# Output projections of a four-layer trunk: sums of squares issued three groups behind, products only beside whole groups

**Profiler page.** How to read it: one execution, slowest core, us unless ns; L and a number is a source line. 1 busy time by engine, 2 the same in 40 slices (tenths; PEclk the granted TensorE clock), 3 DMA queues, 4 the chain that set the end, 5 groups by cost and what they waited for, 6 DMA issues and landing times.

```text
span 3444.5 us, 46312 instructions; the slowest of 8 cores (3440.7 to 3444.5 us)
## 1 busy us (share of the span) xinstructions
PE 3257.6 (95%) x16889; PEld 1581.6 (46%) x17210; DVE 1390.4 (40%) x2009; ACT 1202.7 (35%) x1790; POOL 291.7 (8%) x385
## 2 busy tenths in 40 slices
PE   6999999999999889999999898999999998999998
PEld 3444444444455434444445443444445554444443
DVE  4344431112667761111463445111145778511116
ACT  4666511001466641101246664110125665311013
POOL 2000000000022200000020000000001332000000
PEclk9999999999999999999999999999999999999999
DMA  5111032122022113122110110312211221131212
GB/s 140 20 20 25 14 64 48 26 44 40 16 35 36 30 26 62 35 38 44 26 22 8 32 31 14 65 32 45 37 22 28 41 35 32 25 65 30 46 25 98
DMA packets 42685, 131.09 MB, mean 38 GB/s; under 512 B 4416, under 2 KB 5120, under 8 KB 42464
## 3 DMA queue, kind: packets, MB, share of 16 engines
q0 software_dynamic: 33264, 110.67, 19.0%
q1 hardware_dynamic: 9200, 17.44, 1.6%
HBM read 230.17 MB, written 8.59 MB: 69 GB/s over the span
## 4 chain that ended last, share of the span: by engine, by line
PE 85%; DVE 5%; issue 4%; ACT 4%; DMA 1%; POOL 1%; DVEq 0%; ACTq 0%; another core or an unknown queue 0%; SPq 0%; POOLq 0%
PE ps L318 33%; PE ps L620 11%; PE ps L328 9%; PE ps L1075 7%; PE ps L513 6%; PE ps L483 5%; PE ps L1008 3%; PE ps L942 3%; PE ps L795 2%; PE ps L1124 2%; DVE xT_sb L488 1%; DVE hT_sb L420 1%; PE ps L863 1%; PE ps L360 1%; ACT U L990 1%
## 5 line engine op out<-in xcount | busy, mean ns | idle before, releaser
L318 PE MATMUL ps<-hT_sb,ring 128*128 128x512 bf16 x5144 | 1128.5, 379 | 12.3 <-ACT U L597 6.7
L318 PEld LDWEIGHTS ps<-hT_sb,ring 128*128 128x128 bf16 x5248 | 513.2, 98 | 626.8 <-issue 8.5
L597 ACT ACTIVATE U<-ps 128x2048 bf16<-128x2048 f32 x88 | 165.2, 1877 | 1371.4 <-PE ps L318 1371.3
L600 DVE TENSOR_TENSOR U<-U,ps 128x2048 bf16<-128x2048 bf16 x84 | 192.2, 2288 | 947.3 <-PE ps L318 923.0
L620 PE MATMUL ps<-U,ring 128*128 128x512 bf16 x1756 | 385.2, 379 | 1.8
L1075 PE MATMUL ps<-hT_sb,ring 128*128 128x512 bf16 x1504 | 353.2, 381 | 30.3 <-DVE U L1105 16.5
L990 ACT ACTIVATE U<-ps 128x512 bf16<-128x512 f32 (+3 forms) x640 | 304.2, 536 | 196.4 <-PE ps L946 106.4
L328 PE MATMUL ps<-hT_sb,ring 128*128 128x512 bf16 x1496 | 350.2, 379 | 4.3 <-DMA ring<-ab_qk 1.5
L620 PEld LDWEIGHTS ps<-U,ring 128*128 128x128 bf16 x1792 | 175.3, 98 | 211.5
L1008 PE MATMUL ps<-U 128*128 128x512 bf16 (+3 forms) x616 | 210.2, 345 | 32.6 <-ACT U L990 31.7
L1075 PEld LDWEIGHTS ps<-hT_sb,ring 128*128 128x128 bf16 x1536 | 145.8, 98 | 198.8 <-issue 45.2
(11 more groups left out here) (135 smaller groups left out, 2876.3 us busy)
## 6 DMA issues: line engine op xcount, KB each, us to landing
ring<-ffn_in POOLq DMA_DIRECT2D x88, 512.0 KB, 5.1
ring<-ffn_out POOLq DMA_DIRECT2D x16, 896.0 KB, 7.9
U<-ffn_out POOLq DMA_DIRECT2D x16, 512.0 KB, 12.9
yT<-xT_sb SPq DMA_DIRECT2D x16, 512.0 KB, 3.4
ring<-c_v POOLq DMA_DIRECT2D x14, 512.0 KB, 5.1
xT_sb<-xT SPq DMA_DIRECT2D x6, 1024.0 KB, 21.0
ring<-ab_qk POOLq DMA_DIRECT2D x8, 512.0 KB, 5.6
ring<-ab_cx POOLq DMA_DIRECT2D x8, 512.0 KB, 6.5
```

What stands on the lines that cost most here:

```text
L318: inst = nc.tensor.matmul(ps[0:m, banks[tt], :], lhsT=w.ap[:, kc, c0:c0 + m], rhs=hT[:, kc, tt * 512:(tt + 1) * 512], start=(kc == 0), sto ...
L600: T.op(DVE, lambda: nc.vector.tensor_tensor(out=v4(ubuf(jj, 1).ap), in0=v4(st.ap), in1=ps[:, 4:8, :], op=ALU.mult), reads=flat_res(st, ban ...
```

**Starting point.**

| | us |
|---|---|
| measured, median of 3 | 3446.34 |
| profiled execution | 3445.57 |
| its span, slowest core | 3444.5 |
| TensorE matmul busy | 3257.6 (95%) |
| VectorE busy | 1390.4 (40%) |
| ScalarE busy | 1202.7 (35%) |
| matmul share of the chain that ended last | 85% |
| VectorE's share of that chain | 5% |

**Computes.**

```python
for layer in range(DEPTH):
    h = rms_norm(x, norm_mix[layer])
    ...
    # both mixers end in: (mixed @ w_out), 1024 x 1024
    x = x + mix
    h = rms_norm(x, norm_ffn[layer])      # x * rsqrt(mean(x*x) + eps) * g
    x = x + swiglu(h, ffn_w_in[layer], ffn_w_out[layer])
return rms_norm(x, final_norm)
```

**Change tried.** Sums of squares are issued three completed steps behind instead of two. Products are issued only beside whole groups, none beside a one-matmul piece: one beside a group of tile 2, two beside any other, whatever the length of the list. Before, one went beside each completed step, or two when more than eight were waiting. The number of matmuls, adds, squares and products is the same.

```diff
@@ OutProj.step
                 if last:
                     self.nm.square(t, dc)
-                    self.nm.apply(1 if len(self.nm.todo) <= NKC else 2)
+                    if jb - ja > 1:
+                        self.nm.apply(1 if t == 2 else 2)
                     self.done.append((t, dc))
-                    if len(self.done) > 2:
+                    if len(self.done) > 3:
                         self.nm.ss(*self.done.pop(0))
```

**Effect.** The kernel now needs 0.87% less time.

The changed kernel takes 0.9913 of the time of the kernel before, 95% interval [0.9899, 0.9927]: 3446.3 us becomes about 3416 us. A second set of timings gave 0.9914 [0.9896, 0.9932]. In some executions of either kernel the cores of one or both halves of the chip show a lower mean granted clock (down to 0.83, against 0.99 or more) and take longer; all ratios here compare the undisturbed executions, and the trace shown is of such a one (3415.77 us, span 3414.7 us, granted clock 0.996).

The account below looks back on a forecast made before the run. TensorE was to bound the cycle at 2.82 us, VectorE about equal. Per layer 8.5 us gained less 2 given back, 5.5 to 6 with friction, times four: 23 us, so 3423 us, range 3414 to 3435.

Parts of the forecast that it names:

- The main cause: Mixer output projections: each cycle's third sum waits for its group's add and square; issued three behind, that wait goes.
- The price of a matmul: Output projections on TensorE: one matmul takes 1.73/8 = 0.217 us, so a cycle of 13 needs 2.82 us.
- The gross gain: Each mixer's output projection: about 1.06 us lost in each of 8 cycles, some 8.5 us per layer, all recovered.
- The loss at the end: Beside tile 3 VectorE falls about 2 us behind over 8 steps; the last leftover sum waits 1 to 2 us.
- The crowding beside tile 1: VectorE per cycle: three adds and one product, 2.84 us, about TensorE's 2.82; with the old two products 3.6 us.
- friction: At each layer's own last jobs: lowers the net gain from 6.5 us at best to 5.5 to 6 us.
- The last stage: The final norm has the same work left and stays within 1 us.
- The other side: Next stage: VectorE's backlog sets when tile 3 is normalised, TensorE waits there, 3454 us; chance of slower 0.02.

**Why the prediction was right, and where it was off.**

In the seam between a mixer and the next stage, TensorE works in cycles of 13 matmuls: a whole group of eight, then sum of squares, one-matmul piece, sum, piece, sum. Each group or piece ends in a residual add on VectorE and a square on ScalarE, which its sum of squares needs; products are VectorE's normalisation of an earlier tile.

**The main cause, right.** The forecast was that a sum of squares issued two steps behind waits for the add and the square of the whole group just finished, once per cycle, and that three steps behind it would not. The runs show this to be the main cause: with the later sums alone the kernel took 0.9935 of the time of before (-22 us), with the products' new places alone 0.9991 (-3 us, and the interval reaches 1.0001), with both 0.9913 (-30 us). The cycle went from 3.88 to 2.81 us in the trace; the forecast had 2.82.

**The price of a matmul, right.** 0.217 us was taken from eight matmuls in 1.73 us, at a granted clock of 1.00 in this stretch, the 2.4 GHz level. The Trainium skill, "TensorE: Matmul & The Clock Gate", section "Back-to-back issue gap", gives 2.5 ns over N/2.4 ns for a lone matmul of N columns, which is 0.216 us at 512. The matmuls of these seams, back to back and each with its own weight load, take that time; the 0.131 us that the same section gives for such a stream does not appear in them, and the measurement decides.

**The gross gain, mis-sized.** The forecast put 1.06 us in each of 8 cycles, 8.5 us in every seam. In the first seam the steps of tiles 0 to 2 took 31.14 us and now take 24.90. They hold 102 matmuls before, 22.1 us at 0.217, and 101 after, 21.9 us, as one sum more is put off. So 9.0 us were lost before, close to the forecast's 8.5, but 3.0 us are still lost, and 6.0 us were gained. The step that failed is that the whole loss goes; the forecast allowed 0.5 to 1 us per seam for what stays at the entry. Two waits stayed, 2.6 us of the 7.2 us that TensorE's waits for squares were there. TensorE's timeline of the changed kernel shows the second:

```profile
411.21 0.38 PE L360 MATMUL ps<-U,cst_sb 128*128 128x512 bf16 x1
411.43 0.38 PE L483 MATMUL ps<-U 128*128 128x512 bf16 x1
412.79 0.38 PE L360 MATMUL ps<-U,cst_sb 128*128 128x512 bf16 x1 [0.98 <-ACT U L349]
```

and VectorE's timeline at the same time its cause:

```profile
410.24 0.75 DVE L420 SCALAR_TENSOR_TENSOR hT_sb<-xT_sb,small_sb,U 128x512 bf16<-128x512 f32 x1 [0.88 <-ACT U L408]
410.91 1.87 DVE L488 TENSOR_TENSOR xT_sb<-xT_sb,ps 128x512 f32<-128x512 f32 x3
```

The first product of tile 0 stands in VectorE's queue ahead of three adds and waits 0.88 us for the Exp (L408) that makes its factor; the adds wait with it, and through the squares so does TensorE. That is read from the timeline, and no run took the product away. It does not explain all of the 0.98 us: the square that the sum waits for starts at 412.02, 0.43 us behind the end of its add, where 0.09 to 0.20 us is usual in this seam, and what held it is open. The other wait is the entry: the first sum of the seam waits for its add and square whichever kernel it is, 1.81 us before and 1.59 us after. By the changed kernel's timeline its cause is of the same kind, though no run tested it: ahead of the adds VectorE holds the last attention head's normalisation (L961), which starts at 395.17 after 0.82 us of waiting for an Exp, and the adds follow from 395.90 on. The forecast multiplied a wait of the middle by all eight cycles, the first one included.

**The loss at the end, wrong.** The forecast charged 2 us per seam: beside tile 3 VectorE was to fall behind (2.2 us for one add and two products against 1.95 us of TensorE) and the last sum was to wait 1 to 2 us in the next stage. The trace of the changed kernel shows neither. VectorE's timeline beside tile 3:

```profile
428.39 0.68 DVE L488 TENSOR_TENSOR xT_sb<-xT_sb,ps 128x512 f32<-128x512 f32 x1
428.99 1.41 DVE L420 SCALAR_TENSOR_TENSOR hT_sb<-xT_sb,small_sb,U 128x512 bf16<-128x512 f32 x2
430.32 0.68 DVE L488 TENSOR_TENSOR xT_sb<-xT_sb,ps 128x512 f32<-128x512 f32 x1
430.91 1.41 DVE L420 SCALAR_TENSOR_TENSOR hT_sb<-xT_sb,small_sb,U 128x512 bf16<-128x512 f32 x2
432.24 0.68 DVE L488 TENSOR_TENSOR xT_sb<-xT_sb,ps 128x512 f32<-128x512 f32 x1
```

From add to add it takes 430.32 - 428.39 = 1.93 us, just TensorE's 1.94. The step that failed was adding listed durations: 0.68 and 1.41 make 2.09, and three single ones 0.68 + 0.75 + 0.75 make 2.18, but an operation starts 0.60 us after an add of 0.68 us, and 0.66 to 0.67 us after a product of 0.75 us. So the seam's last eight steps take 15.54 us before (424.31 to 439.85) and 15.54 us after (418.44 to 433.98), and the three leftover sums follow the next stage's first eight matmuls at once.

**The crowding beside tile 1, half seen.** The forecast counted two products per cycle for the kernel before. The rule of before gives one per completed step, and a cycle completes three. The trace with the later sums alone has them alternate with the adds, 3.78 us per cycle against 2.81. By this the products' new places, worth 2.2 us alone, are worth 30.0 - 23.2 = 6.8 us on top of the later sums.

**The sum.** The forecast had 8.5 us of gross gain per seam, 2 us given back and 0.5 to 1 us of friction, so 23 us in all; measured were 6.0 to 8.8 us per seam, 7.5 in the mean, and nothing given back, so 30 us. The gross gain was too high and the loss never came; that these two errors partly cancelled, and left the time inside the range, was luck. The last stage was to change by less than 1 us, and it did: from its first late projection matmul to the end it takes 28.7 us before (3415.76 to 3444.5) and 29.0 us after (3385.72 to 3414.7). The HGRN seams gave more than the first attention seam, 8.8 and 7.3 against 6.0 us. In the first of them TensorE waits at the entry for three sums before the change (0.48, 1.23 and 1.06 us) and for two after it (0.27 and 1.22 us), which is part of that; the rest of the difference between seams was not traced further.

**The other side, not met.** The strongest way to a slower kernel was that VectorE's backlog would decide when tile 3 is normalised, and the next stage would wait. By the trace VectorE keeps TensorE's pace beside tile 3. In the 18 us behind the first seam, 434 to 452, TensorE's only wait is one of 1.7 us for ScalarE's gate activation, which was there before the change as well, 1.7 us long; none is for a product or a sum of squares.

**What to carry to other kernels.**

Where one engine's instruction closes a loop through two others (matmul, add, square, matmul), count what stands between it and its source in its own queue, in time and not in steps: two steps that are one matmul each hide 0.87 us with their sums, a whole group 1.73 us more, and the loop here was 1.76 us long (404.26 to 406.02 in the trace before). Take start-to-start distances from a stretch where the engine is busy, not the sum of listed durations, before calling it a bound. And once such a wait is gone, look at what is queued ahead of the operations on that loop: the old places of the products cost 2 to 3 us beside a waiting TensorE and 7 us beside a full one.

**What the runs showed of the hardware.**

Consecutive VectorE operations overlap in the records: an add on 128x512 lasts 0.68 us and the next operation starts 0.60 us after it, a product lasts 0.75 us and the next starts 0.66 to 0.67 us after it. The starts are thus 0.08 to 0.09 us closer than a listed duration, and sums of listed durations overstate a busy VectorE by about an eighth. The Trainium skill, "VectorE: DVE Perf Modes", section "The DRAIN you can't avoid", says that the next operation does not start until the pipe has emptied, and that one which is not held starts earlier. The trace agrees with the second half of this, if a record ends with the pipe empty.
